# Squares from the transposed tokens, and loads issued by need, in the opening of a hybrid GLA/NSA block on Trainium2

## The chip, the cores and the metric

One Trainium2 chip, eight cores. Cores 1, 3, 5 and 7 each own 64 of the 256 tokens and do the work for them; cores 0, 2, 4 and 6 run the same program on zeros, and their row indices lie out of bounds, so that their gathers of weights move nothing. All other loads move on all eight. The metric is the device time of the slowest core, in microseconds (us).

## The reference

One block of depth 1, for 256 tokens of width 2048, all in float32.

```
h = rms_norm(x, g_mix)
z = h @ w_in          # gq gk gv gr glr nq nkv ngate mgate
log_a = log_sigmoid(glr @ w_gate + b_gate) / 16      # glr has rank 16
o_gla = rms_norm(chunked gated linear attention(gq, gk, gv, log_a)) * silu(gr)
o_nsa = gates * (compressed, selected and window attention of nq over nkv)
merged = sigmoid(mgate_a) * (o_gla @ w_proj_gla) + sigmoid(mgate_b) * (o_nsa @ w_proj_nsa)
x = x + merged @ w_out
h = rms_norm(x, g_ffn)
x = x + (silu(h @ w_ffn_gate) * (h @ w_ffn_up)) @ w_ffn_down
out = rms_norm(x, g_final)
```

The opening computes, for every token, the root of the mean of its squares (`rs`), and `h` without that root, which is multiplied in later: `h = x * g_mix`, times `rs` at the eviction.

## The kernel before

**Stream of weights.** All weights come as blocks of 128 x 2048 float32 (1 MB). GpSimd issues one gather (`ring <- wstream`, L436) for each, in a fixed order, into a ring of 8 slots (10 later on); the last 178 blocks come as 89 pairs (`double <- wpairs`, L458) into 8 double slots. A slot is gathered again when TensorE has counted up `block_done` for the block that was in it. The first eight slots are cleared ahead of their gather, half by GpSimd (L423), half by VectorE (L1164).

**Order of the work on TensorE.** 32 key/value steps (four steps, or blocks, for each of eight units: gk0, gk1, kc, vc, ks, kw, vs, vw) with own blocks between them: `kv 0, own 0, kv 1, own 1, ...`, one own block for each of the first six steps and about three for each later one; from step 20 a compression block too. After the steps come the attention over keys, the projections, the feed-forward part. What is done after a step is written out by hand in `after_step` on TensorE, and as `if s == n` in the loops of ScalarE and VectorE.

**A key/value block** (`kv_block`, L582) uses three products for float32 accuracy: w_hi*h_hi, w_hi*h_lo, w_lo*h_hi. ScalarE makes w_hi (`split`, L930), VectorE w_lo = w - w_hi (L1211), each in two halves; the buffers of the halves are free again when TensorE is through with the half before. h_hi and h_lo are made in four quarters, each quarter in the step whose k tiles it holds: ScalarE h_hi = x_T * g_mix (`upper_parts`, L897), VectorE h_lo (`lower_parts`, L1176). Step s < 4 needs quarter s. x_T, the transposed tokens (2 MB in four quarters of 0.5 MB), lies where h_lo is written. An own block (`own_block`, L553) multiplies h_own_T, the core's own 64 tokens transposed, after VectorE has put g_mix into it (`own_gains`, L1184).

**The loads on SP's queue**, before: row_index, par, x_T quarter 0, [quarter 0 landed] quarter 1, own_T, [kv 0 landed] quarters 2 and 3, x_in (the own tokens, 0.5 MB), const_first, h_tok (all tokens by rows, 2 x 1 MB, L406), ws, w_gate, const_rest, gains, w2. GpSimd waits for quarter 1 of x_T before it issues the second gather.

**Squares.** After split 2, ScalarE squares x_in (L904) and both halves of h_tok (L909) and sums along the row into `sumsq`. TensorE sums the own tokens' over groups after step 2 (`own_sum`, L504); VectorE and ScalarE form `rs` at step 3 (`roots_in`), TensorE spreads it as a row (`root_row`, L622) and multiplies `h` by the 16 low-rank columns of ws (`low_rank`, L612: 16 k tiles, each with h_hi and h_lo). h_tok is read once more, by `gla_mix` from step 14 on.

Of the kernel before, what the change touches and what calls it, by code (L numbers as in the profile page):

```python
# [25 lines left out]
ALU = mybir.AluOpType  # L26
# [47 lines left out]
Q = 32  # L74
# [9 lines left out]
def unit_table():  # L84
# [4 lines left out]
    for n in range(FFN):  # L89
# [35 lines left out]
CONSTS = dict(ident=P, same_token=P, causal_bias=SEQ, cmp_bias=STRIDE, cmp_valid=STRIDE, gla_mask=NT * GLA_HEADS * T,  # L125
              own_slice=OWNERS, chunk_before=NCH, chunk_upto=NCH)
FIRST = CONSTS["ident"] + CONSTS["same_token"]
# [78 lines left out]
def build(nc, wstream, wpairs, x_all, x_rows, own_rows, x_own, rows, consts, params, wsmall, w_gate, w2, out_gains, out):  # L206
    with ExitStack() as ctx:
# [48 lines left out]
        x_in = at("x_in", (P, U, COL), R_GATE_A)  # L256
        x_T = at("x_T", (P, KT, SEQ), R_H + 16 * K)
# [24 lines left out]
        square_junk = at("square_junk", (P, D), R_LOG)  # L282
        own_junk = at("own_junk", (P, U * COL), R_B)
# [16 lines left out]
        def late(name, *shape):  # L300
# [28 lines left out]
        names = """const_landed rows_landed own_T_landed xT_landed0 xT_landed1 xT_landed2 xT_landed3 own_ready h_lo_ready xres_landed pool_zeroed dve_zeroed par_landed x_landed0 x_landed1 xown_landed ws_landed gate_landed  # L329
# [3 lines left out]
            hi_ready lo_ready kv_half_done h_hi_ready lr_hi_ready lr_lo_ready sumsq_in ms_ready root_ready rs_ready  # L333
# [58 lines left out]
        def _(sp):  # L392
# [17 lines left out]
            sp.dma_start(gains_sb[:, :], out_gains).then_inc(S["gains_landed"], 16)  # L410
            sp.dma_start(w2_sb[:, :, :, :], w2).then_inc(S["w2_landed"], 16)
# [9 lines left out]
        def _(pool):  # L421
# [42 lines left out]
        def _(pe):  # L464
# [138 lines left out]
            def low_rank():  # L603


                pe.wait_ge(S["ws_landed"], 16)
# [256 lines left out]
        def _(act):  # L863
# [147 lines left out]
            for s in range(STEPS):  # L1011
# [3 lines left out]
                if s == 2:  # L1015
                    squares()
# [618 lines left out]
```

## Time and profile before

| | us |
|---|---|
| median of 3 runs | 870.77 |
| the runs | 866.09, 870.77, 911.86 |
| the profiled execution | 866.42 |
| its span on core 7, the slowest | 864.6 |
| spans of cores 1, 3, 5 | 862.0, 862.7, 863.1 |
| TensorE busy | 769.5 (89%) |
| VectorE, ScalarE, GpSimd busy | 197.1, 142.7, 237.6 |
| DMA | 331.81 MB, mean 384 GB/s |

The profile is of core 7. Busy time is a sum over all stages; a chain of waits follows back, from the last instruction, what each one waited for.

### The profile page before, as it was taken

The numbers are of one execution on the slowest core, as the hardware profiler recorded it, in microseconds if no ns is written. First come the engines' busy times: TensorE is split into PE (matmuls) and PEld (weight loads), VectorE is DVE, ScalarE is ACT, GpSimd is POOL, SyncE is SP. The second block draws the span as 40 slices with busy tenths as digits, with TensorE's granted clock in tenths as the row PEclk, the third lists the DMA queues.
The fourth block names the chain that finished last, engine by engine and source line by source line (L and its number), as shares of the span: only waits on it lengthen the run. The fifth ranks groups of instructions, "written<-read, shape, count | busy, mean of one in ns | idle before, by whom it ended". The sixth has DMA issues, their size and how long they took to land.

```text
span 864.6 us, 9578 instructions; the slowest of 8 cores (774.8 to 864.6 us)
## 1 busy us (share of the span) xinstructions
PE 769.5 (89%) x4186; PEld 395.3 (46%) x4186; DVE 197.1 (23%) x300; ACT 142.7 (17%) x214; POOL 237.6 (27%) x231
## 2 busy tenths in 40 slices
PE   6499999999999999999999999977877777877775
PEld 4377766667666765555444333322222223422221
DVE  6243662422253122222244010100000000000001
ACT  3262523121202112232242000200000000000000
POOL 4431333422243344353301222222212121211200
PEclk9699999999999999999999999999999999999999
DMA  8995699988679999999999999999999999999994
GB/s 225 385 405 197 262 354 360 362 330 328 242 314 368 401 409 418 415 378 426 420 431 430 400 430 431 431 428 433 431 429 434 428 434 428 431 429 431 431 431 200
DMA packets 34180, 331.81 MB, mean 384 GB/s; under 512 B 4053, under 2 KB 4181, under 8 KB 5850
## 3 DMA queue, kind: packets, MB, share of 16 engines
q0 software_dynamic: 31536, 322.98, 90.6%
q1 hardware_dynamic: 2602, 8.22, 3.0%
q8 instruction: 33, 0.54, 0.2%
q14 instruction: 9, 0.07, 0.0%
HBM read 330.66 MB, written 0.52 MB: 383 GB/s over the span
## 4 chain that ended last, share of the span: by engine, by line
PE 61%; DMA 34%; ACT 2%; DVE 1%; issue 1%; POOL 0%; SPq 0%; DVEq 0%; POOLq 0%; ACTq 0%
DMA double<-wpairs,row_index 31%; PE bank L553 31%; PE bank L582 15%; PE bank L574 5%; DMA ring<-wstream,row_index 2%; PE bank L686 2%; PE bank L597 2%; DMA x_T<-x_rows 1%; PE bank L749 1%; PE bank L497 1%; PE bank L724 1%; PE bank L734 0%; PE bank L673 0%; PE bank L612 0%; PE bank L746 0%
## 5 line engine op out<-in xcount | busy, mean ns | idle before, releaser
L436 POOL DMA_INDIRECT ring<-wstream,row_index x130 | 141.5, 1089 | 254.5 <-PE bank L582 148.0
L553 PE MATMUL bank<-double,f_T 128*64 128x512 f32 (+1 forms) x768 | 161.6, 562 | 42.3 <-DMA double<-wpairs,row_index 42.3
L458 POOL DMA_INDIRECT double<-wpairs,row_index x89 | 87.8, 986 | 328.2 <-PE bank L553 318.6
L553 PE MATMUL bank<-ring,h_own_T 128*64 128x512 f32 x576 | 131.7, 603 | 6.3 <-DMA ring<-wstream,row_index 6.3
L582 PE MATMUL bank<-h_hi,w_hi 128*128 128x256 f32 x384 | 113.4, 295 | 9.2 <-DVE w_lo L1211 9.2
L553 PEld LDWEIGHTS bank<-double,f_T 128*64 128x64 f32 x768 | 53.4, 136 | 145.9 <-issue 87.7
L1211 DVE TENSOR_TENSOR w_lo<-ring,w_hi 128x1024 fp32r<-128x1024 f32 x64 | 77.1, 1224 | 187.0 <-ACT w_hi L930 187.0
L582 PE MATMUL bank<-h_lo,w_hi 128*128 128x256 f32 x384 | 110.5, 288 | 0.0
L582 PE MATMUL bank<-h_hi,w_lo 128*128 128x256 f32 x384 | 110.3, 287 | 0.0
L930 ACT ACTIVATE w_hi<-ring 128x1024 fp32r<-128x1024 f32 x64 | 66.2, 1054 | 262.5 <-PE bank L582 145.6
L553 PE MATMUL bank<-double,act_T 128*64 128x512 f32 x352 | 80.6, 599 | 25.0 <-DMA double<-wpairs,row_index 24.9
L582 PEld LDWEIGHTS bank<-h_hi,w_hi 128*128 128x128 f32 x384 | 75.5, 197 | 19.1 <-issue 18.9
L582 PEld LDWEIGHTS bank<-h_lo,w_hi 128*128 128x128 f32 x384 | 75.6, 197 | 0.1
L582 PEld LDWEIGHTS bank<-h_hi,w_lo 128*128 128x128 f32 x384 | 75.5, 197 | 0.0
L553 PEld LDWEIGHTS bank<-ring,h_own_T 128*64 128x64 f32 x576 | 39.2, 138 | 77.7 <-issue 74.8
L553 PEld LDWEIGHTS bank<-double,act_T 128*64 128x64 f32 x352 | 23.4, 136 | 81.4 <-DMA double<-wpairs,row_index 42.1
L1092 ACT ACTIVATE ffn_gate<-bank,rs 128x512 f32<-128x512 f32 (+1 forms) x6 | 3.9, 652 | 178.2 <-PE bank L553 178.1
L553 PE MATMUL bank<-ring,u_T 128*64 128x512 f32 x128 | 28.7, 596 | 0.0
L553 PE MATMUL bank<-double,m_T 128*64 128x512 f32 x128 | 28.1, 594 | 0.0
L553 PE MATMUL bank<-double,on_T 128*64 128x512 f32 x128 | 27.9, 594 | 0.0
L553 PE MATMUL bank<-double,og_T 128*64 128x512 f32 x112 | 27.1, 605 | 0.0
L574 PE MATMUL bank<-w_hi,h_hi 128*128 128x512 f32 x64 | 25.8, 404 | 0.0
(175 smaller groups left out, 506.3 us busy)
## 6 DMA issues: line engine op xcount, KB each, us to landing
ring<-wstream,row_index POOLq DMA_INDIRECT x130, 8.8
x_T<-x_rows SPq DMA_DIRECT2D x4, 512.0 KB, 6.3
h_tok<-x_all SPq DMA_DIRECT2D x2, 1024.0 KB, 19.5
double<-wpairs,row_index POOLq DMA_INDIRECT x89, 34.3
h_own_T<-own_rows SPq DMA_DIRECT2D x1, 512.0 KB, 8.0
x_in<-x_own SPq DMA_DIRECT2D x1, 512.0 KB, 8.8
ws<-wsmall SPq DMA_DIRECT2D x1, 512.0 KB, 24.8
w_gate_sb<-w_gate SPq DMA_DIRECT2D x1, 512.0 KB, 28.8
```

Of the source, the lines that this page charges most:

```text
L436: nc.gpsimd.indirect_dma_start(ring[PLACES[n][0]][:, :], None, stream_rows, bass.IndirectOffsetOnAxis(ap=row_index[:, 0:1], axis=0), eleme ...
L458: nc.gpsimd.indirect_dma_start(double[d][:, :], None, pair_rows, bass.IndirectOffsetOnAxis(ap=row_index[:, 0:1], axis=0), element_offset=m ...
L497: end = nc.tensor.transpose(bank[:, i * P:(i + 1) * P], st[:, i * P:(i + 1) * P], ident[:, :])
L553: end = nc.tensor.matmul(acc_of(name)[j * T:(j + 1) * T, 0:width], stationary(name, k, j), w[:, i * width:(i + 1) * width], start=k == 0 a ...
L574: end = nc.tensor.matmul(pair[t][:, :], h[:, k, rows], w[half][:, cols], start=k == 0 and m == 0, stop=k == KT - 1 and m == 2)
L582: end = nc.tensor.matmul(o, w[half][:, cols], h[:, k, :], start=k == 0 and f % 2 == 0 and m == 0, stop=k == KT - 1 and f % 2 == 1 and m == 2)
L597: end = nc.tensor.matmul(bank[n * HALF:n * HALF + NC4, 0:CMP_HIDDEN], flat[n][:, l, :, :].rearrange("p h j -> p (h j)"), w[:, (4 * n + i) ...
L686: end = nc.tensor.matmul(bank[:, i * SEQ:(i + 1) * SEQ], h_tok[:, t, k * P:(k + 1) * P], attn[:, t, :], start=t == 0, stop=t == NT - 1)
L724: nc.tensor.matmul(pair[0][:, :], q, ksw_T[:, :, g, :], start=True, stop=True)
L749: end = nc.tensor.matmul(o, vsw[:, n, t, g * HD:(g + 1) * HD], p_T[i % 2][:, n, t, :], start=False, stop=n == 1 and t == NT - 1)
L930: nc.scalar.activation(w_hi[half][:, :], part, ACT.Copy).then_inc(S["hi_ready"], 1)
L1211: nc.vector.tensor_tensor(w_lo[half][:, :], part, f32(w_hi[half][:, :]), ALU.subtract).then_inc(S["lo_ready"], 1)
```

## The change

- Each quarter of x_T is squared by ScalarE as it stands (`squares(c)`, after split c) into `sq`. VectorE folds the 16 k tiles into one (`fold`, `fold_rest`) and picks the own tokens with own_slice. TensorE sums over the partitions with a column of ones (`token_sums`, after step 3): two columns for all tokens, one for the own ones.
- x_in is not loaded at the opening, and its square and that of h_tok go. x_T gets a place of its own (where h_tok comes later), so it lives on after h_lo.
- SP's order: quarter 0, [kv 0 landed] own_T, quarter 1, [kv 1 landed] quarters 2 and 3, [kv 2 landed] const_first (with own_slice in it), ws, w_gate, const_rest, gains, [h_lo, squares and low rank done] h_tok, w2. `gla_mix` waits for h_tok.
- GpSimd no longer waits for quarter 1.
- `low_rank` multiplies x_T itself, with g_mix put into ws by VectorE (`low_rank_gains`): 16 products instead of 32.
- Roots, low rank, decay gates and what follows them up to log_decays come one step later.

```diff
@@ sync @@
-            for c in range(4):
-                if c == 1:
-                    sp.wait_ge(S["xT_landed0"], 16)
-                if c == 2:
-                    sp.dma_start(h_own_T[:, :, :], own_rows).then_inc(S["own_T_landed"], 16)
-                    sp.wait_ge(S[f"landed{PLACES[PLACE['kv', 0]][0]}"], 16)
-                sp.dma_start(x_T[:, 4 * c:4 * c + 4, :], x_rows[c]).then_inc(S[f"xT_landed{c}"], 16)
-            sp.dma_start(x_in[:, :, :], x_own).then_inc(S["xown_landed"], 16)
+            quarter(0)
+            wait_block(PLACE["kv", 0])
+            sp.dma_start(h_own_T[:, :, :], own_rows).then_inc(S["own_T_landed"], 16)
+            quarter(1)
+            wait_block(PLACE["kv", 1])
+            quarter(2)
+            quarter(3)
+            wait_block(PLACE["kv", 2])
             sp.dma_start(const_first[:, :], consts[:, 0:FIRST]).then_inc(S["const_landed"], 16)
-            for t in range(NT):
-                sp.dma_start(h_tok[:, t, :], x_all[t]).then_inc(S[f"x_landed{t}"], 16)
             sp.dma_start(ws[:, :, :], wsmall).then_inc(S["ws_landed"], 16)
...
+            sp.wait_ge(S["h_lo_ready"], KV_BLOCKS)
+            sp.wait_ge(S["squares_ready"], 4)
+            wait_tp(sp, "glr")
+            for t in range(NT):
+                sp.dma_start(h_tok[:, t, :], x_all[t]).then_inc(S[f"x_landed{t}"], 16)
@@ gpsimd @@
             for n in range(SLOTS):
-                if n == 1:
-                    pool.wait_ge(S["xT_landed1"], 16)
                 gather(n)
@@ tensor @@
                 for k in range(KT):
                     rows = slice(k % 4 * Q, (k % 4 + 1) * Q)
-                    for h in (h_hi, h_lo):
-                        end = nc.tensor.matmul(bank[rows, 0:SEQ], ws[:, k, 0:Q], f32(h[:, k, :]),
-                                               start=k < 4 and h is h_hi, stop=k >= KT - 4 and h is h_lo)
+                    end = nc.tensor.matmul(bank[rows, 0:SEQ], ws[:, k, 0:Q], x_T[:, k, :], start=k < 4,
+                                           stop=k >= KT - 4)
...
+            def token_sums():
+
+                pe.wait_ge(S["ones_ready"], 1)
+                pe.wait_ge(S["folded"], 1)
+                bank = take_tp("sum_in")
+                parts = [sq[:, 0, t * P:(t + 1) * P] for t in range(NT)] + [sq_own[:, :, :].rearrange("p j t -> p (j t)")]
+                for c, part in enumerate(parts):
+                    end = nc.tensor.matmul(bank[:, c:c + 1], part, ones[:, 0:1], start=True, stop=True)
+                end.then_inc(S["tp_ready"], 1)
...
-            after_step = {2: own_sum, 3: root_row_and_low_rank, 4: decay_gates(0, 1), 5: decays_and_branches,
+            after_step = {3: token_sums, 4: root_row_and_low_rank, 5: decay_gates(0, 1), 6: decays_and_branches,
@@ scalar @@
+            def squares(c):
+
+                part = slice(4 * c, 4 * c + 4)
+                nc.scalar.activation(sq[:, part, :], x_T[:, part, :], ACT.Square).then_inc(S["squares_ready"], 1)
...
-                if s == 2:
-                    squares()
-                if s == 3:
+                if s < KV_BLOCKS:
+                    squares(s)
+                if s == 4:
                     roots_in()
@@ vector @@
+            def fold(c):
+
+                dve.wait_ge(S["squares_ready"], c + 1)
+                step(nc.vector.tensor_tensor(sq[:, 0:4, :], sq[:, 0:4, :], sq[:, 4 * c:4 * c + 4, :], ALU.add))
+
+            def fold_rest():
+
+                step(nc.vector.tensor_tensor(sq[:, 0:2, :], sq[:, 0:2, :], sq[:, 2:4, :], ALU.add))
+                step(nc.vector.tensor_tensor(sq[:, 0, :], sq[:, 0, :], sq[:, 1, :], ALU.add))
+                dve.wait_ge(S["const_landed"], 16)
...
+            def low_rank_gains():
+
+                dve.wait_ge(S["ws_landed"], 16)
+                g = gains(C_GMIX).rearrange("p (k a) -> p k a", a=1).broadcast_to([P, KT, GATE_RANK])
+                nc.vector.tensor_tensor(ws[:, :, 0:GATE_RANK], ws[:, :, 0:GATE_RANK], g, ALU.mult).then_inc(S["ws_ready"], 1)
...
+                if s == 2:
+                    fold(1)
                 if s == 3:
+                    fold(2)
+                    fold(3)
+                    fold_rest()
+                    low_rank_gains()
+                if s == 4:
                     roots_in()
-                if s == 4:
+                if s == 5:
                     low_rank()
```

## Rows read from the trace of the kernel before

**Rows 1.** The cores, span and mean granted TensorE clock.

```profile
core 5: 863.1 us, clock 0.987
...
core 7: 864.6 us, clock 0.986
```

**Rows 2.** The page, DMA's busy share in 40 slices, in tenths.

```profile
DMA  8995699988679999999999999999999999999994
```

**Rows 3.** Core 7 in stretches: length, busy PE PEld DVE ACT POOL, clock, DMA, GB/s.

```profile
90.00:100.00 10.00, 10.00 (x67) 6.79 (x68) 3.39 (x4) 8.75 (x7) 2.49 (x3) 1.00 0.39 139
...
220.00:240.00 20.00, 20.00 (x114) 12.27 (x111) 5.06 (x5) 3.60 (x4) 6.92 (x7) 1.00 0.69 263
...
600.00:700.00 100.00, 76.87 (x340) 23.77 (x340) 4.95 (x7) 1.38 (x2) 20.61 (x21) 1.00 1.01 431
```

**Rows 4.** Chain of waits of core 7: start us, us, what.

```profile
17.73 16.05 DMA ring<-wstream,row_index
...
36.26 8.70 PE bank L582 x48
...
47.17 2.01 ACT square_junk L909 x2
...
55.86 5.99 PE bank L582 x48
61.84 1.87 PE bank L553 x8
...
64.35 3.66 PE bank L612 x64
...
549.17 31.63 DMA double<-wpairs,row_index
```

**Rows 5.** Timeline of core 7, first 22 us: start, us, engine, what [idle before].

```profile
4.02 1.13 POOL L436 DMA_INDIRECT ring<-wstream,row_index  x1 [1.47 <-DVE ring L1164]
...
7.17 1.71 ACT L897 ACTIVATE h_hi<-x_T,par 128x256 fp32r<-128x256 f32 x4 [2.22 <-DMA x_T<-x_rows]
...
9.89 1.54 DVE L1176 SCALAR_TENSOR_TENSOR h_lo<-x_T,par,h_hi 128x256 fp32r<-128x256 f32 x4
...
11.43 2.00 ACT L930 ACTIVATE w_hi<-ring 128x1024 fp32r<-128x1024 f32 x2 [2.56 <-DMA ring<-wstream,row_index]
...
14.63 1.12 POOL L436 DMA_INDIRECT ring<-wstream,row_index  x1 [9.48 <-DMA x_T<-x_rows]
...
21.10 0.28 PE L582 MATMUL bank<-h_hi,w_lo 128*128 128x256 f32 x1
```

**Rows 6.** Stretches of 2 us of core 7, columns as in rows 3.

```profile
16.00:18.00 2.00, 2.00 (x12) 2.00 (x11) 2.00 (x5) 0.00 (x0) 1.84 (x2) 0.50 0.88 326
...
32.00:34.00 2.00, 0.00 (x0) 0.00 (x0) 0.00 (x0) 0.20 (x1) 0.99 (x1) 0.50 1.01 424
```

**Rows 7.** VectorE and TensorE operations of core 7.

```profile
L1211 DVE TENSOR_TENSOR w_lo<-ring,w_hi 128x1024 fp32r<-128x1024 f32 x64 | 77.1, 1224 | 187.0 <-ACT w_hi L930 187.0
...
54.55 0.38 PE L504 MATMUL bank<-sumsq,const_first 128*128 128x1 f32 x2
...
144.05 0.88 DVE L1280 SCALAR_TENSOR_TENSOR q_dec<-bank,q_dec 128x128 f32<-128x128 f32 x4
```

**Rows 8.** DMA queues in 36 to 45, and x_T's time to landing.

```profile
q0 software_dynamic: 361, 2.68, 70.8%
q1 hardware_dynamic: 354, 1.11, 30.6%
...
x_T<-x_rows SPq DMA_DIRECT2D x4, 512.0 KB, 6.3
```

**Rows 9.** Core 6, GB/s in 40 slices of 1.5 us.

```profile
GB/s 0 76 91 213 6 44 298 292 284 320 352 215 326 339 317 352 312 323 310 285 42 0 0 0 0 0 0 0 0 0 0 0 0 11 0 0 0 0 0 0
```

**Rows 10.** Chain of waits of core 5.

```profile
34.56 7.86 PE bank L582 x48
...
53.32 5.99 PE bank L582 x48
```

More of the change, by code:

```diff
@@ L281, in build @@
         h_tok = at("h_tok", (P, NT, D), R_X)
-        square_junk = at("square_junk", (P, D), R_LOG)
-        own_junk = at("own_junk", (P, U * COL), R_B)
+        x_T = at("x_T", (P, KT, SEQ), R_X)
+        sq = at("sq", (P, KT, SEQ), R_GK)
+        sq_own = at("sq_own", (P, J, T), R_HID)
         gk_T = at("gk_T", (P, GF, SEQ), R_GK)
@@ L395, in _, with quarter, wait_block @@
             sp.dma_start(par[:, :], params).then_inc(S["par_landed"], 16)
-            for c in range(4):
-                if c == 1:
-                    sp.wait_ge(S["xT_landed0"], 16)
-                if c == 2:
-                    sp.dma_start(h_own_T[:, :, :], own_rows).then_inc(S["own_T_landed"], 16)
-                    sp.wait_ge(S[f"landed{PLACES[PLACE['kv', 0]][0]}"], 16)
-                sp.dma_start(x_T[:, 4 * c:4 * c + 4, :], x_rows[c]).then_inc(S[f"xT_landed{c}"], 16)
-            sp.dma_start(x_in[:, :, :], x_own).then_inc(S["xown_landed"], 16)
+            def quarter(c):
+                sp.dma_start(x_T[:, 4 * c:4 * c + 4, :], x_rows[c]).then_inc(S[f"xT_landed{c}"], 16)
+            def wait_block(n):
+                slot, held, _ = PLACES[n]
+                sp.wait_ge(S[f"landed{slot}"], 16 * (held + 1))
+            quarter(0)
[6 more added lines that the diff above has]
+            wait_block(PLACE["kv", 2])
             sp.dma_start(const_first[:, :], consts[:, 0:FIRST]).then_inc(S["const_landed"], 16)
-            for t in range(NT):
-                sp.dma_start(h_tok[:, t, :], x_all[t]).then_inc(S[f"x_landed{t}"], 16)
             sp.dma_start(ws[:, :, :], wsmall).then_inc(S["ws_landed"], 16)
@@ L899, in upper_parts @@
                 end.then_inc(S["h_hi_ready"], 1)
-            def squares():
-                act.wait_ge(S["xown_landed"], 16)
-                nc.scalar.activation(own_junk[:, :], x_in[:, :, :].rearrange("p u c -> p (u c)"), ACT.Square,
-                                     accum_out=sumsq[:, 2:3]).then_inc(S["sumsq_in"], 1)
-                for t in range(NT):
-                    act.wait_ge(S[f"x_landed{t}"], 16)
-                    act.wait_ge(S["sumsq_in"], t + 1)
-                    nc.scalar.activation(square_junk[:, :], h_tok[:, t, :], ACT.Square,
-                                         accum_out=sumsq[:, t:t + 1]).then_inc(S["sumsq_in"], 1)
+            def squares(c):
+                part = slice(4 * c, 4 * c + 4)
+                nc.scalar.activation(sq[:, part, :], x_T[:, part, :], ACT.Square).then_inc(S["squares_ready"], 1)
             def roots_in():
                 act.wait_ge(S["ms_in_ready"], 1)
+                act.wait_ge(*tp_stored("sum_in"))
                 root(slice(0, 3))
@@ L1178, in lower_parts @@
                 ins.then_inc(S["h_lo_ready"], 1)
+            def fold(c):
[5 more added lines that the diff above has]
+                dve.wait_ge(S["const_landed"], 16)
+                own = const["own_slice"]
+                for i in range(OWNERS):
+                    part = sq[:, 0:1, i * T:(i + 1) * T].broadcast_to([P, J, T])
+                    if i == 0:
+                        ins = nc.vector.tensor_scalar(sq_own[:, :, :], part, own[:, 0:1], None, ALU.mult)
+                    else:
+                        ins = nc.vector.scalar_tensor_tensor(sq_own[:, :, :], part, own[:, i:i + 1], sq_own[:, :, :],
+                                                             ALU.mult, ALU.add)
+                    if i < OWNERS - 1:
+                        step(ins)
+                ins.then_inc(S["folded"], 1)
+            def low_rank_gains():
+                dve.wait_ge(S["ws_landed"], 16)
+                g = gains(C_GMIX).rearrange("p (k a) -> p k a", a=1).broadcast_to([P, KT, GATE_RANK])
+                nc.vector.tensor_tensor(ws[:, :, 0:GATE_RANK], ws[:, :, 0:GATE_RANK], g, ALU.mult).then_inc(S["ws_ready"], 1)
             def own_gains():
@@ L1188, in roots_in @@
                 wait_tp(dve, "sum_in")
-                mean(slice(2, 3), tp_bank("sum_in")[:, 0:1], D).then_inc(tp_stored("sum_in")[0], 1)
-                dve.wait_ge(S["sumsq_in"], 1 + NT)
-                mean(slice(0, 2), sumsq[:, 0:2], D).then_inc(S["ms_in_ready"], 1)
+                mean(slice(0, 2), tp_bank("sum_in")[:, 0:2], D).then_inc(S["ms_in_ready"], 1)
+                mean(slice(2, 3), tp_bank("sum_in")[:, 2:3], D).then_inc(tp_stored("sum_in")[0], 1)
                 reciprocal_root(slice(0, 3))
```

35 lines of the change are left out of this document (14 added, 21 removed).

## The prediction

> **What bounds the kernel now.** I read five views in this order: spans of the cores, the page's strip of slices, stretches of 10 to 100 us, the chain of waits, and the timeline of the first 60 us. The spans say who counts: the working cores 1, 3, 5 and 7 [rows 1]. The strip of DMA shows two regimes [rows 2]. From slice 13 (260 us) on the 16 DMA engines are full to the end: 431 GB/s in 600 to 700, with TensorE only 77% busy [rows 3]. The chain there stands on a pair of blocks in flight for 31.6 us, and seven such steps follow it [rows 4]. Nothing that TensorE saves behind that point is worth anything. Ahead of it the DMA is not full: share 0.39 in 90 to 100 and 0.69 in 220 to 240 while TensorE is busy the whole time [rows 3]. There the DMA waits for ring slots, and slots come free as TensorE finishes blocks. So the end is: the time at which TensorE has worked off the key/value steps, plus a tail of fixed bytes at a fixed rate. A microsecond that TensorE gains before about 260 us moves the tail forward by a microsecond.
>
> What TensorE loses ahead of 68 us is then the whole matter. In the chain [rows 4] it waits 16.05 us for a gather (issued at 17.73), works the second key/value block in 8.70 us where a later one takes 5.99, and is held again at 47 to 56 us, when ScalarE squares h_tok before it makes the last quarter of h_hi. The timeline gives the causes [rows 5]. The gather for the first own block waited 9.48 us, until 14.63, for a quarter of x_T. Everything behind it on GpSimd's queue, ring clears included, slid with it. ScalarE and VectorE were ready much earlier. In 16 to 18 and in 32 to 34 the granted clock is 0.50, the lower level of 1.2 GHz; TensorE had been idle before each [rows 6].
>
> **The change, part by part.**
> The *gathers*. Without the wait, own block 0 is issued right behind the first, at about 5.4 (4.02 + 1.13 + a gap), and the following ones with their clears by about 8.5, 10, 11, 14, 17 and 18.5. Issue no longer limits; bytes do.
>
> The *first block*. q0 of x_T lands about 7.2 as before. The gather of kv 0 has no second quarter beside it and lands some 0.5 to 1 us earlier than 11.43, but VectorE ends h_lo only at 11.43 (9.89 + 1.54) [rows 5] and needs 1.22 for w_lo [rows 7]: kv 0 starts at 13.0 instead of 13.9. Its own 7.5 us (its last matmul begins at 21.10 [rows 5]), with the low clock in them [rows 6], I leave: end 20.4.
>
> The *second quarter of x_T*. This is the price of the change. It was issued at about 7.2; now own_T and it are issued only when kv 0 has landed, at about 10.7, and meet a queue of gathers. What they get is the disputed number. In 36 to 45, small rows of SP moved 1.11 MB beside 2.68 MB of gathers, a 30% share [rows 8]. With a third, from 12.0 on, the 1.05 MB of own_T and quarter 1 end after 3.15 MB in all. The rate is about 300 GB/s and not 425 because the idle core of the pair loads too: it moves 280 to 350 GB/s until about 31 us [rows 9], and when it stops the working core goes to 424 [rows 6]. It will still load in this stretch, so 3.15 MB take 10 us and quarter 1 lands at 22 to 23. Bounds from rows: 6.3 us to land, the median of x_T before [rows 8], gives 17.5; behind all eight gathers it is about 33. I take 22.5, nearest to the 30% row. The Trainium skill (DMA: Bandwidth & Descriptors, section Queues, rings and completion order) says that a DMA engine turns from one queue to the next only after a whole packet of several descriptors. If a packet here held an engine's whole part of one load, own_T and quarter 1 would alternate with gathers one for one, quarter 1 would land some 1.5 us earlier, and the sum below would be 853.5.
>
> The quarter then needs h_hi 1.71, h_lo 1.54 and w_lo 1.22 with small gaps, 4.7 us in all [rows 5, 7]: kv 1 starts at 27.2, not 36.26. Own block 0 has run by then (own_T lands at about 18, plus 1.2 for its gains), so TensorE stood idle for some 5 us and I expect a low clock again. kv 1 costs between 5.94 and 8.70; I take 7.9, as core 5 shows it [rows 10]. It ends at 35.1 instead of 44.96: gain 9.9.
>
> *From there to the end of step 3.* Quarters 2 and 3 are issued at the landing of kv 1 (about 19) and land by 30, before TensorE asks. Own block 1, kv 2 and own block 2 are 1.9 + 6.0 + 1.9 as ever [rows 4]. The two squarings of h_tok and one of x_in (a square of h_tok is 2.01 us in the chain [rows 4], all three with their sums 5.2) are replaced by four squares of 128x1024, about 1.05 each, spread over four steps, beside TensorE work. kv 3 so starts at 44.8, not 55.86 [rows 4]. Gain 11.1. Removing x_in (0.5 MB) helps the idle cores' traffic too; that is inside the 300 GB/s. Constants, ws and the gate are issued at the landing of kv 2, about 27; their 1.6 MB land by 38, needed at 45.
>
> *VectorE's new work.* Three folds of 128x1024 at 1.22 (nearest row: w_lo, same size [rows 7]), two smaller ones of 0.65 and 0.4, four selections of 128x128 at 0.22 [rows 7], gains of ws 0.35, and gaps: about 6 us, of which 5 fall in one piece behind split 3. Counted from the end of kv 2, VectorE is done with split 3 at 2.3, with the folds and ws at 7.6 and with the first w_lo of kv 4 at 8.9; TensorE asks for it at 1.9 + 6.0 + 1.9 + 0.6 = 10.4. Cover 1.5 us; if it is gone, each us beyond goes to the end. Three column sums instead of two, 0.19 us each on TensorE [rows 7]: 0.6 us, now bare where the old sum lay in a stall: loss 0.6. roots, low rank and decays each come one step later; each keeps at least one block of 6 us of cover, the roots 5 us.
>
> *Low rank.* 3.66 us for 64 recorded instructions [rows 4], half of them go: gain 1.83. This stretch is bound by TensorE, so it counts.
>
> *h_tok.* 2.1 MB issued after the low rank, about 58 us, 5 us of DMA at 425 GB/s. From there to 100 us the DMA is idle about half the time [rows 3], some 17 us or more, and its reader comes at step 14. Cost 0. If that cover were gone, up to 5 us. w2 and the later x_res stand behind it on SP's queue; both are wanted after 250 us. What is queued behind SP's three new waits for landings are only the loads named.
>
> **Sum.** 11.1 - 0.6 + 1.83 = 12.3 us on core 7. Core 5 began kv 3 2.5 us earlier, yet its span is only 1.5 us shorter [rows 1, 10]; it gains 2.5 less, so core 5 and not core 7 sets the time: 863.1 - 9.8 = 853.3. The profiled execution took 866.4 for a span of 864.6, so 1.8 lies around it: 855.1. The runs shown are 866.1, 870.8 and 911.9; the profiled time is near the lowest. **Forecast 855 us**, 11 less than the profiled one.
>
> **Rivals.**
> *A, the loads get through.* Own_T and quarter 1 land in their old 6 to 8 us (17.5 to 19). For it: x_T's median of 6.3 beside other traffic [rows 8]. Against it: the 30% share. Kv 1 starts at 23, TensorE has hardly been idle, the clock stays up and kv 1 costs 5.9: 6 us more, 849.
> *B, slower than before: quarter 1 stands behind the ring.* If the gathers already queued go first, seven blocks and one refill, quarter 1 lands at 33 to 35 and kv 1 starts at 38 to 40, against 36.3. It costs 8.7 at the low clock and the stall at kv 3 and the low rank give back 2.4: 867 to 868. It decides once quarter 1 lands after 33. Against it: in 36 to 45 SP's bytes moved while gathers were queued [rows 8].
> *C, VectorE late.* Folds run longer, or wait for ws or constants behind the SP queue, and kv 4 starts 3 to 5 us late: 859. Against it: 1.5 us of cover and a landing at 38.
> *D, the gain does not reach the end.* The refills keep the DMA at 0.8 to 0.9 in slices 6 to 10 [rows 2]; if the DMA became the bound there because it has 12 us less, TensorE would wait. Steps of 11.2 us ask 4.2 MB, 373 GB/s of 430, and x_in's and h_tok's bytes moved to where it idles, so I think not; with h_tok's 5 us and the even core's beside it uncovered, 862.
>
> **How the numbers follow.** Forecast 0.52, A 0.22, B 0.04, C 0.12, D 0.10. The range of 8 in 10 takes the forecast with its own spread (quarter 1 at 21 to 25, kv 1 at 5.9 to 8.7: 851 to 859), most of A and C: 848 to 862. A measurement of this kernel tells about 2% from no change, 17 us; only A and the best of the forecast reach it: faster 0.27, same 0.70, slower 0.03.
>
> **What the profile after would show.** kv 0 at 13.0; own block 0 at about 20.5 without a wait; quarter 1 landing at 22 to 23 and kv 1 at 27; a clock of 0.5 in 28 to 32; no squares between the splits of kv 2 and kv 3 longer than 1.1; kv 3 at 45; low rank 1.8 us; h_tok landing at 60 to 68 with DMA share near 1 there alone; all later stretches as before, 11 to 12 us earlier. I would be wrong if quarter 1 lands far from 22.5, or if kv 4 waits for w_lo.

## The result, and the profile after

The changed kernel takes 857.4 us (median of 4 runs, 857.2 to 858.4). Against runs of the kernel before on the same chip the ratio is 0.9875, with a 95% interval of 0.9828 to 0.9922; in a later set of runs, beside many more of the kernel before, it was 0.9893 (0.9871 to 0.9916). Some executions of every kernel are some per cent longer at a lower granted clock (of the kernel before, 911.9 and one more of 912.6), and medians and ratios in this document leave those out. Forecast were 855 us and a range of 848 to 862. So the kernel is 1.1 to 1.25% faster, a difference that the repeated runs do tell from no change; the prediction had said that only 2% could be told. The profiled execution took 857.46 for a span of 855.7.

The spans, which answer to [rows 1], and the DMA's strip, which answers to [rows 2]:

```profile
core 5: 855.7 us, clock 0.992
...
core 7: 855.6 us, clock 0.991
```

```profile
DMA  8978799896889999999999999999999999999994
```

Core 5 gained 7.4 us, core 7 gained 9.0. Core 5 is now the slowest, as forecast, but by 0.1 us only; in two of the four runs it is core 7. From slice 13 on the strip is what it was: full to the end.

The chain of core 7, the same places as in [rows 4] (L590 is a key/value block, L774 the new column sums, L629 the row of roots, L619 the low rank):

```profile
12.31 11.84 DMA x_T<-x_rows
...
28.87 8.55 PE bank L590 x48
...
39.28 5.94 PE bank L590 x48
...
47.09 5.94 PE bank L590 x48
...
54.90 0.76 PE bank L774 x6
55.66 5.85 PE bank L590 x48
...
63.37 0.64 PE bank L629 x4
64.01 1.86 PE bank L619 x32
65.88 5.94 PE bank L590 x48
...
539.26 32.30 DMA double<-wpairs,row_index
```

The 16.05 us for a gather are gone. In their place TensorE waits for the second quarter of x_T, and kv 1 starts at 28.87 instead of 36.26. kv 3 starts at 47.09 instead of 55.86, right behind own block 2; nothing holds it. The low rank is 1.86 instead of 3.66. The first wait for a pair of blocks is at 539.26 instead of 549.17: 9.9 us earlier, which is what kv 7 gained too (90.73 against 100.66 in the chains).

The timeline of core 5, start and length, shows who made kv 1 wait. On SP's queue and GpSimd's (as in [rows 5]):

```profile
5.42 0.99 POOL L446 DMA_INDIRECT ring<-wstream,row_index  x1 [0.27 <-issue]
```

```profile
10.97 0.33 SPq L405 DMA_DIRECT2D h_own_T<-own_rows  x1
11.34 6.80 SPq L396 DMA_DIRECT2D x_T<-x_rows  x3
```

On ScalarE, VectorE and TensorE:

```profile
23.50 1.70 ACT L910 ACTIVATE h_hi<-x_T,par 128x256 fp32r<-128x256 f32 x4 [9.57 <-DMA x_T<-x_rows]
```

```profile
19.74 1.23 DVE L1219 TENSOR_TENSOR h_own_T<-h_own_T,par 128x1024 f32<-128x1024 f32 x1 [5.31 <-DMA h_own_T<-own_rows]
```

```profile
21.02 1.94 PE L561 MATMUL bank<-ring,h_own_T 128*64 128x512 f32 x8 [1.60 <-DVE h_own_T L1219]
28.20 0.55 PE L590 MATMUL bank<-h_hi,w_hi 128*128 128x256 f32 x1 [5.24 <-DVE w_lo L1245]
```

Own_T was used 8.8 us and quarter 1 some 12 us after they were issued. TensorE stood for 5.24 us, and the first products of kv 1 last 0.55: that is the lower clock, as in the stretch of 28 to 30 (the last three columns are the granted clock, the DMA's share and GB/s, as in [rows 6]):

```profile
14.00:16.00 2.00, 2.00 (x19) 2.00 (x18) 0.43 (x1) 0.00 (x0) 1.84 (x3) 1.00 0.99 403
...
28.00:30.00 2.00, 1.80 (x8) 1.83 (x9) 1.51 (x3) 1.65 (x5) 0.00 (x0) 0.50 0.89 328
```

Which queue moved what, packets and MB, on core 5: first 12.4 to 14, then 18 to 20 (q0 are the gathers, q1 SP's loads, as in [rows 8]):

```profile
q0 software_dynamic: 79, 0.54, 90.1%
```

```profile
q0 software_dynamic: 85, 0.59, 70.3%
q1 hardware_dynamic: 79, 0.26, 32.0%
```

In the first stretch SP's loads, issued at 11 and 11.3, have not moved a byte: there is no row of q1. Their first packet starts at 14.8. In the second, packets of the two queues alternate one for one: put end to end by their starts and lengths, the packets of 15.2 to 20 us make 16 chains, in which almost every packet of one queue follows one of the other. Since a packet of x_T is half as long, SP gets a third of the bytes. Core 6, the idle core beside core 7, as in [rows 9], now loads in short bursts:

```profile
GB/s 0 66 87 200 33 0 137 352 208 3 68 314 290 28 7 184 337 327 230 3 0 0 0 0 0 0 11 5 0 0 0 0 0 0 0 0 11 82 257 360
```

### The profile page after: what moved, and what is told of

Same layout as the page of the kernel before. It is cut to its first block, busy times and chain, and to the rows that moved or that the text cites. A ratio compares the mean times of both kernels' runs of the same rounds, so it can differ in the third digit from the quotient of the medians.

```text
span 855.7 us, 9534 instructions; the slowest of 8 cores (763.6 to 855.7 us)
## 1 busy us (share of the span) xinstructions
PE 767.2 (90%) x4158; PEld 392.6 (46%) x4158; DVE 203.5 (24%) x310; ACT 141.3 (17%) x212; POOL 240.9 (28%) x231
## 4 chain that ended last, share of the span: by engine, by line
PE 62%; DMA 34%; DVE 1%; issue 1%; ACT 1%; DVEq 0%; POOLq 0%; SPq 0%; ACTq 0%
DMA double<-wpairs,row_index 32%; PE bank L561 32%; PE bank L590 16%; PE bank L582 5%; PE bank L694 2%; PE bank L605 2%; DMA x_T<-x_rows 1%; PE bank L757 1%; PE bank L732 1%; DMA ring<-wstream,row_index 1%; PE bank L505 1%; PE bank L742 0%; PE bank L680 0%; PE bank L754 0%; PE bank L652 0%
## 5 line engine op out<-in xcount | busy, mean ns | idle before, releaser
L446 POOL DMA_INDIRECT ring<-wstream,row_index x130 | 144.4, 1111 | 240.8 <-PE bank L590 139.8
L561 PE MATMUL bank<-ring,h_own_T 128*64 128x512 f32 x576 | 129.9, 597 | 1.6 <-DVE h_own_T L1219 1.6
L561 PEld LDWEIGHTS bank<-double,f_T 128*64 128x64 f32 x768 | 53.3, 136 | 147.5 <-issue 87.8
L590 PE MATMUL bank<-h_hi,w_hi 128*128 128x256 f32 x384 | 112.5, 293 | 7.5 <-DVE w_lo L1245 7.5
L590 PE MATMUL bank<-h_lo,w_hi 128*128 128x256 f32 x384 | 109.6, 285 | 0.0
L590 PE MATMUL bank<-h_hi,w_lo 128*128 128x256 f32 x384 | 109.5, 285 | 0.0
L590 PEld LDWEIGHTS bank<-h_hi,w_hi 128*128 128x128 f32 x384 | 74.7, 194 | 16.5 <-issue 16.3
L590 PEld LDWEIGHTS bank<-h_lo,w_hi 128*128 128x128 f32 x384 | 74.7, 195 | 0.1
L590 PEld LDWEIGHTS bank<-h_hi,w_lo 128*128 128x128 f32 x384 | 74.6, 194 | 0.0
L1538 DVE SCALAR_TENSOR_TENSOR ffn_gate<-bank,rs,ffn_gate 128x512 f32<-128x512 f32 (+1 forms) x6 | 4.2, 706 | 95.5 <-ACT ffn_gate L1099 95.5
## 6 DMA issues: line engine op xcount, KB each, us to landing
double<-wpairs,row_index POOLq DMA_INDIRECT x89, 34.3
ws<-wsmall SPq DMA_DIRECT2D x1, 512.0 KB, 13.3
w_gate_sb<-w_gate SPq DMA_DIRECT2D x1, 512.0 KB, 16.5
```

The source lines that it names most:

```text
L446: nc.gpsimd.indirect_dma_start(ring[PLACES[n][0]][:, :], None, stream_rows, bass.IndirectOffsetOnAxis(ap=row_index[:, 0:1], axis=0), eleme ...
L561: end = nc.tensor.matmul(acc_of(name)[j * T:(j + 1) * T, 0:width], stationary(name, k, j), w[:, i * width:(i + 1) * width], start=k == 0 a ...
L590: end = nc.tensor.matmul(o, w[half][:, cols], h[:, k, :], start=k == 0 and f % 2 == 0 and m == 0, stop=k == KT - 1 and f % 2 == 1 and m == 2)
```

## The experiments

The table gives, for each kernel, the start of kv 7 and the span, each as the mean of the four working cores of its profile, the ratio to the kernel before on its chip, and the median time.

| kernel | kv 7 | span | span less kv 7 | ratio (95%) | median, us |
|---|---|---|---|---|---|
| before | 98.8 | 863.1 | 764.3 | 1 | 868.4 |
| after | 90.4 | 855.4 | 765.0 | 0.9875 (0.9828 to 0.9922) | 857.4 |
| e12 after, again | 90.4 | 854.9 | 764.5 | 0.9893 (0.9871 to 0.9916) | 857.6 |
| e1 before, no wait | 102.5 | 868.5 | 766.0 | 1.0131 (1.0085 to 1.0177) | 878.0 |
| e14 before, squares later | 97.0 | 861.9 | 764.9 | 0.9981 (0.9958 to 1.0004) | 865.1 |
| e9 both | 91.6 | 855.5 | 763.9 | 0.9921 (0.9904 to 0.9939) | 859.4 |
| e2 after, wait back | 94.5 | 861.4 | 766.9 | 0.9985 (0.9954 to 1.0015) | 866.5 |
| e3 quarter 1 at once | 85.6 | 850.8 | 765.2 | 0.9884 (0.9802 to 0.9965) | 853.7 |
| e8 quarter 1 at landing | 86.2 | 850.7 | 764.5 | 0.9846 (0.9825 to 0.9867) | 854.0 |
| e13 quarter 1 ahead of own_T | 86.5 | 850.9 | 764.4 | 0.9905 (0.9868 to 0.9942) | 856.1 |
| e4 filled | 88.7 | 853.1 | 764.4 | 0.9908 (0.9866 to 0.995) | 856.3 |
| e10 two quarters earlier | 84.7 | 849.5 | 764.8 | 0.9837 (0.9815 to 0.986) | 852.6 |
| e11 old low rank | 92.2 | 857.2 | 765.0 | 0.9955 (0.9929 to 0.9981) | 861.8 |
| e5 more bytes | 89.8 | 854.2 | 764.4 | 0.9912 (0.988 to 0.9943) | 859.1 |
| e6 repeat early | 95.8 | 861.3 | 765.5 | 1.0008 (0.9969 to 1.0047) | 865.8 |
| e7 repeat late | 90.8 | 855.5 | 764.7 | 0.9903 (0.9881 to 0.9924) | 858.1 |

The fourth column is the finding that carries the others: whatever is done to the opening, the rest takes 764 to 767 us on the mean of the four cores. A time is that of the slowest core, so it can lie above the mean span by more than kv 7 explains: in e1, e2 and e6 one core alone took 769 to 774 us behind its kv 7 (see the end).

**Where the bound lies: e6 and e7.** e6 makes the low-rank product four times, e7 one transposition of the feed-forward part nine times more.

```diff
-                for k in range(KT):
+                for k in [*range(KT)] * 4:
```

> The changed kernel with the low-rank product made four times over (the last one counts), 5.6 us more of TensorE at about 64 us. Theory (what TensorE gains or loses before about 260 us moves the end one for one): kv 5 and all that follows come 5.6 us later, the first wait for a pair of blocks at 545 instead of 539, time 863. Rival (the DMA's bytes bound the whole and TensorE's lead only fills the ring): the end stays at 857 to 858.

```diff
                     pe.wait_ge(*acc_stored(f"fu{n}"))
+                    if n == 0:
+                        bank = take_tp("act0")
+                        for i in [*range(4)] * 9:
+                            nc.tensor.transpose(bank[:, i * P:(i + 1) * P], act_st[:, i * P:(i + 1) * P], ident[:, :])
```

> The changed kernel with one transposition of the feed-forward part (at about 500 us) made nine times more, some 5.3 us more of TensorE. Theory: the DMA engines are full there and 39 us ahead of TensorE; TensorE meets the first wait for a pair 5 us later and the end stays within 1 us of 857. Rival (TensorE is the bound up to 540 us): 862 to 863.

The spans of the working cores, e6 and then e7:

```profile
core 1: 861.4 us, clock 0.990
...
core 3: 860.2 us, clock 0.986
...
core 5: 859.3 us, clock 0.992
...
core 7: 864.1 us, clock 0.991
```

```profile
core 1: 855.7 us, clock 0.992
...
core 3: 855.1 us, clock 0.994
...
core 5: 856.4 us, clock 0.991
...
core 7: 854.6 us, clock 0.995
```

5.6 us of TensorE at 64 us cost 5.4 us at kv 7 and 5.9 us of mean span. The median, 865.8, is 2.8 above the 863 expected, and core 7 alone ends late in the profile. The transpositions of e7 did not run where its text says: on all four cores they stand at 572 to 574 us and take 4.1 us, not 5.3 at about 500. Core 7:

```profile
538.80 31.77 DMA double<-wpairs,row_index
...
572.55 4.08 PE bank L841 x36
...
579.74 29.73 DMA double<-wpairs,row_index
```

The next wait for a pair is 29.73 us, where the changed kernel has 34.28, so the wait took them in, and they cost 0.1 us of mean span. The first step of the prediction stands in this form: one for one at 64 us, nothing behind the first wait for a pair (539 us). What a microsecond is worth between the two, and that the border lies at about 260 us, no run tests.

**The wait alone: e1.**

```diff
             for n in range(SLOTS):
-                if n == 1:
-                    pool.wait_ge(S["xT_landed1"], 16)
                 gather(n)
```

> The kernel before without GpSimd's wait for quarter 1 of x_T; all loads, squares and the low rank as before. Theory (the wait on GpSimd is the largest single cause, loads by need a smaller one): own block 0 starts at about 21.5, the gather of kv 1 lands at about 25 beside SP's loads, kv 1 starts at about 27 to 28 and still costs 8 at the low clock; kv 3 still waits 1.3 us for the squares of h_tok; kv 7 starts 7 to 8 us earlier than in the kernel before (93 against 100.7), time 859. Rival (the bytes of x_in and h_tok in the opening are the cause, not the wait): the gathers are issued early but land as late as before, kv 1 at 33 or later, time 864 to 866.

My theory fell here: the kernel got slower, by 1.3% (median 878.0). ScalarE of core 7:

```profile
45.19 1.91 ACT L907 ACTIVATE square_junk<-h_tok 128x2048 f32<-128x2048 f32 x1 [6.60 <-DMA h_tok<-x_all]
...
50.11 1.91 ACT L907 ACTIVATE square_junk<-h_tok 128x2048 f32<-128x2048 f32 x1 [2.92 <-DMA h_tok<-x_all]
...
52.02 1.69 ACT L895 ACTIVATE h_hi<-x_T,par 128x256 fp32r<-128x256 f32 x4
```

and TensorE:

```profile
56.69 0.55 PE L580 MATMUL bank<-h_hi,w_hi 128*128 128x256 f32 x1 [14.54 <-DVE w_lo L1209]
```

The early gathers did what was expected (kv 1 at 26.0, kv 2 at 34.0). But they took the DMA's time from h_tok, which now landed at 45 and 50 us, and its squares stand on ScalarE ahead of the last quarter of h_hi. In the kernel before they had landed at 31 and 36, long before their squares. TensorE waited 14.54 us for kv 3, where it had waited about 1 before, and worked it at the lower clock. On the mean of the four cores kv 3 starts 1.7 us later than in the kernel before and takes 1.9 us more, which is the loss of 3.7 at kv 7.

**The order of the squares: e14 and e9.** Both keep x_in, h_tok, their loads and the old low rank. Squares go behind split 3, and roots, low rank, gates and what hangs on them come a step later; e14 keeps GpSimd's wait, e9 has it removed.

```diff
                 split(s)
-                if s == 2:
+                if s == 3:
                     squares()
-                if s == 3:
+                if s == 4:
                     roots_in()
...
-            after_step = {2: own_sum, 3: root_row_and_low_rank, 4: decay_gates(0, 1), 5: decays_and_branches,
+            after_step = {3: own_sum, 4: root_row_and_low_rank, 5: decay_gates(0, 1), 6: decays_and_branches,
```

> The kernel before with the squares of x_in and h_tok after split 3 and roots, low rank and decay gates a step later, and with GpSimd's wait for quarter 1 kept: the fourth cell beside the kernel before, the wait removed alone, and both. Theory (each part gives almost nothing without the other: the late gathers hold kv 1 at 35, and the squares are then only 1.3 us in the way): kv 3 1.2 us earlier, h_tok has landed at 36 and holds nothing, kv 7 1 us earlier, 865. Rival (the order on ScalarE is worth its 7 to 14 us by itself): 855 to 859.

> The kernel before without GpSimd's wait, and with the squares of x_in and h_tok after split 3 instead of split 2 and roots, low rank and decay gates one step later as in the changed kernel; the loads, their order and the low rank stay as before. Theory (removing the wait alone loses because h_tok, pushed back by the freed gathers to 50 us, stands on ScalarE ahead of the last quarter of h_hi; the order there is the fault, not the bytes): kv 1 at 26, kv 2 at 34, kv 3 at 42 to 45 instead of 56.7, roots at 57 in time for step 4; kv 7 at 89 to 92, time 855 to 858, as good as the whole change within 2 us. Rival (the 2.6 MB themselves hold the gathers back): kv 3's gather lands after 48, time 862 or more.

e14 gives 1.8 us at kv 7 (median 865.1), e1 loses 3.7, both together gain 7.2 (median 859.4; ratio 0.9921). The parts do not add: the order is worth 1.8 us at kv 7 with the wait and 10.9 without it. e9's time is 1.4 us above its range, since the squares now hold kv 4, on core 5 by the second half of h_tok:

```profile
50.67 1.91 ACT L907 ACTIVATE square_junk<-h_tok 128x2048 f32<-128x2048 f32 x1 [2.93 <-DMA h_tok<-x_all]
```

Taking the squares from x_T is then another way to the same end: worth 1.2 us at kv 7 beyond e9, less than the 1.8 of its low rank. But the two kernels differ on the way there. e9 still issues quarter 1 at the landing of quarter 0 and starts kv 3 at 42.0 to 43.5, some 4 us ahead of the changed kernel (46.2 to 47.0); it loses them again at kv 4, where h_tok's squares stand. With the quarter that early and the squares from x_T (e8 below) kv 7 starts at 86.2 against e9's 91.6. So the new squares are worth 5.4 us, low rank and SP's order included, once the quarter is not late.

**The wait put back: e2.**

```diff
             for n in range(SLOTS):
+                if n == 1:
+                    pool.wait_ge(S["xT_landed1"], 16)
                 gather(n)
```

> The changed kernel with GpSimd's wait for quarter 1 put back. Quarter 1 is now issued at the landing of kv 0, so GpSimd stands from 5 to about 17, and the gathers with their clears follow. Theory: quarter 1 lands early (about 17, nothing beside it but own_T and the idle core), kv 1's gather is issued at about 20 and lands at 25 to 26, kv 1 starts at about 28 to 29 like in the changed kernel, but the ring is behind: kv 2 and kv 3 wait for their gathers by 1 to 3 us each; time 858 to 862. Rival (the removed wait is what the gain consists of): all of it is lost, 866.

The chain of its core 7, the DMA's part:

```profile
11.24 4.30 DMA x_T<-x_rows
...
19.31 7.39 DMA ring<-wstream,row_index
26.73 10.05 DMA x_T<-x_rows
```

With own_T ahead of it and no gather beside them, quarter 1 lands 4.3 us after its issue. But kv 1's gather is issued at 19.3, quarter 2 waits for its landing, and kv 2 starts at 41.5 instead of 39.3. kv 7 is 4.1 us late, which is about half of the gain. The median is 866.5 and the ratio 0.9985 (0.9954 to 1.0015), so by the time of the slowest core the rival's 866 came out and none of the gain is left. In the profile core 5 alone ended at 868.9, the others at 858.1 to 859.4, within the 858 to 862 that I expected; why core 5 is late no run shows.

**The bytes: e5.** 2.1 MB more on every core, behind the gains on SP's queue.

```diff
             sp.dma_start(gains_sb[:, :], out_gains).then_inc(S["gains_landed"], 16)
+            for t in range(NT):
+                sp.dma_start(spare[:, t, :], x_all[t]).then_inc(S["spare_landed"], 16)
```

> The changed kernel with 2.1 MB more loaded in the opening, on all eight cores, behind the gains on SP's queue, into memory that is free then; nothing waits for them before step 7. Theory (it is the place of h_tok's squares ahead of h_hi and not its bytes that cost): the idle cores' share takes rate from the gathers in 18 to 30, kv 1 comes 0 to 2 us later, all else is covered: 857 to 859.5. Rival (bytes bound the opening): 2.1 MB at 425 GB/s are 5 us, 862 or more.

Median 859.1, ratio 0.9912 beside 0.9893 of e12 with overlapping intervals; kv 7 of cores 1, 5 and 7 is 0.9 us later on the mean. Core 3 was 5 us earlier (kv 1 at 24.8): there the gathers ran short at 12 to 13.5 us, and own_T's first packet moved 1.6 us after its issue. So 0 to 2 us, as the theory had it. The added loads stand behind the gains, later than x_in and h_tok stood in the kernel before, so what bytes cost at that earlier place is not shown.

**The late quarter: e3, e8 and e13.**

```diff
             quarter(0)
-            wait_block(PLACE["kv", 0])
-            sp.dma_start(h_own_T[:, :, :], own_rows).then_inc(S["own_T_landed"], 16)
             quarter(1)
+            sp.dma_start(h_own_T[:, :, :], own_rows).then_inc(S["own_T_landed"], 16)
             wait_block(PLACE["kv", 1])
```

> The changed kernel with quarter 1 and own_T issued right behind quarter 0, not after the landing of kv 0. Theory (kv 1 waits for the late quarter and nothing else): quarter 1 lands at 12 to 14, kv 0 by 1 to 2 us later (13), kv 1's gather at 19 to 20, kv 1 starts at about 21.5 right behind own block 0 with little idle time and at the full clock: it ends at about 28 instead of 37. The limit is then the landing of the gathers of kv 2 and kv 3 (27 and 33): 6 to 9 us less than the changed kernel, 849 to 851. Rival (bytes bound the opening, so that what one load gains another loses): kv 0 starts 3 us later and kv 2 and kv 3 wait for their gathers; the time stays within 2 us of 857.

kv 0 paid more than expected: it starts at 15.2 to 18.6 (13.3 to 14.4 in the changed kernel) and takes 7.2 to 8.6 us (6.0 to 7.5). kv 7 is still 4.8 us earlier; median 853.7, above the 849 to 851 expected. The interval of its ratio is wide and overlaps that of the changed kernel.

```diff
             quarter(0)
-            wait_block(PLACE["kv", 0])
-            sp.dma_start(h_own_T[:, :, :], own_rows).then_inc(S["own_T_landed"], 16)
+            sp.wait_ge(S["xT_landed0"], 16)
             quarter(1)
+            wait_block(PLACE["kv", 0])
+            sp.dma_start(h_own_T[:, :, :], own_rows).then_inc(S["own_T_landed"], 16)
             wait_block(PLACE["kv", 1])
```

> The changed kernel with quarter 1 issued at the landing of quarter 0 (about 7 us) as in the kernel before; own_T stays behind kv 0. Theory (of the second gather's block only quarter 1 was late; 0.5 MB ahead of kv 0's last bytes costs kv 0 little): kv 0 starts at 13 to 14.5, quarter 1 lands at 15 to 17, own_T at 19 to 20; kv 1 starts at 22.5 to 24 and runs at the full clock or nearly so, ends at 29 to 31 instead of 37; kv 2's quarter (issued at about 20) lands at 27 to 29 and holds it a little: kv 3 at 40 instead of 47, time 850 to 852. Rival (one load's gain is another's loss in a DMA that is full from 8 us on): kv 0 and own block 0 slide by what kv 1 gains, and the time stays within 2 us of 857.

The chain of its core 5, kv 1 and kv 2:

```profile
25.66 5.94 PE bank L591 x48
...
33.51 5.99 PE bank L591 x48
```

kv 0 lost nothing, kv 1 starts 2.5 to 5 us earlier and at the full clock, kv 7 is 4.2 us earlier than in the changed kernel; ratio 0.9846. The median of 854.0 is 2.0 above the 850 to 852 expected: on two cores kv 2 still waits for its quarter, by 1.9 and 3.4 us.

e13 only swaps the two loads behind kv 0.

```diff
             wait_block(PLACE["kv", 0])
+            quarter(1)
             sp.dma_start(h_own_T[:, :, :], own_rows).then_inc(S["own_T_landed"], 16)
-            quarter(1)
```

> The changed kernel with quarter 1 ahead of own_T on SP's queue, both issued at the landing of kv 0 as before. Theory (a load issued into full engines moves nothing for some 3 us and then gets one packet for each packet of the gathers): quarter 1 lands where own_T did, 8 to 9 us after the issue, at 19.5 to 20.5 instead of 23.5 to 24.2; own_T lands at 23.5 to 24 and holds own block 0, which TensorE has ahead of kv 1, until 25: kv 1 starts at 27 to 28, the time is 856 to 858. Rival (quarter 1 is slow because of its own rows or because it is the later of two loads of equal claim): it lands at 22 to 24 in either place.

Quarter 1 is used at 19.8 to 20.2 on three cores, 8 to 9 us after its issue, and own_T at 23.5 to 24.0: each has the time of its place, not of its rows. (On core 5, where the gathers ran short at 12 to 13.5 us, quarter 1 took 6 us and own_T landed at 20.) Own block 0 then ran late and right ahead of kv 1, which starts at 28.42 on core 7, as in the changed kernel (28.87), but costs 5.94 and not 8.55:

```profile
11.41 12.20 DMA h_own_T<-own_rows
...
28.42 5.94 PE bank L590 x48
```

kv 7 is 3.9 us earlier than in the changed kernel, and the median of 856.1 is within the 856 to 858 expected. The profiled execution is the fastest of the eight (855.0), and the intervals of the two ratios overlap.

**The clock: e4.**

```diff
                     own_block(o)
+                if s == 0:
+                    for _ in range(6):
+                        nc.tensor.matmul(tp[1][:, :], attn[:, 0, 0:P], attn[:, :, :].rearrange("p t q -> p (t q)"),
+                                         start=True, stop=True)
```

> The changed kernel with six products of zeros behind own block 0 (0.43 us each at the full clock if two pieces of a record are one product, 0.86 in all), to keep TensorE at work while it waits for quarter 1. They add nothing to the output. Theory (kv 1's 8.4 to 8.7 us against 5.94 come from the clock that fell while TensorE was idle): TensorE is busy until about 28, the granted clock stays at 1.00, kv 1 takes 5.9 to 6.2 and everything behind it comes 2.3 to 2.6 us earlier: 855. Rival (kv 1 is slow for another cause, such as its operands' landing or the halves of w_lo): kv 1 still takes over 8 and the time stays 857 or grows.

Core 7, the clock of 28 to 30 and kv 1 in the chain:

```profile
28.00:30.00 2.00, 2.00 (x8) 0.88 (x7) 2.00 (x3) 2.00 (x4) 0.00 (x0) 1.00 0.93 358
```

```profile
29.82 5.83 PE bank L590 x48
```

The clock stays up and kv 1 takes 5.8 to 5.9 on all cores. It starts 0.1 to 1.7 us later than in the changed kernel: its quarter was used at 24.0 to 25.2 instead of 23.5 to 24.2, and the products end some 0.2 us after its first w_lo. kv 7 is 1.7 us earlier on the mean. The profiled execution took 855.3, the median is 856.3; the ratio of 0.9908 does not tell the kernel from the changed one, so the gain in time is not shown beyond the profile.

**The low rank: e11.**

```diff
-                    end = nc.tensor.matmul(bank[rows, 0:SEQ], ws[:, k, 0:Q], x_T[:, k, :], start=k < 4,
-                                           stop=k >= KT - 4)
+                    for h in (h_hi, h_lo):
+                        end = nc.tensor.matmul(bank[rows, 0:SEQ], ws[:, k, 0:Q], f32(h[:, k, :]),
+                                               start=k < 4 and h is h_hi, stop=k >= KT - 4 and h is h_lo)
```

> The changed kernel with the low rank made of h_hi and h_lo again (32 products), and without the gains on ws. Theory (this stretch is bound by TensorE): the product takes 3.66 instead of 1.86 us, all that follows comes 1.8 us later, 859. Rival (hidden by the ring's lead): 857.

kv 7 is 1.8 us later, the mean span 2.3. The median is 861.8, above the 859 expected.

**A better version: e10**, beside the changed kernel itself on one chip.

```diff
             quarter(0)
+            sp.wait_ge(S["xT_landed0"], 16)
+            quarter(1)
             wait_block(PLACE["kv", 0])
             sp.dma_start(h_own_T[:, :, :], own_rows).then_inc(S["own_T_landed"], 16)
-            quarter(1)
-            wait_block(PLACE["kv", 1])
             quarter(2)
+            wait_block(PLACE["kv", 1])
             quarter(3)
...
                 kv_block(s)
+                if s == 0:
+                    for _ in range(2):
+                        nc.tensor.matmul(tp[1][:, :], attn[:, 0, 0:P], attn[:, :, :].rearrange("p t q -> p (t q)"),
+                                         start=True, stop=True)
```

> The changed kernel itself, on the chip of the next three, to compare them with. Every theory: kv 1 at 28 to 30, kv 7 at 90 to 92, 857 to 858.

> The changed kernel with quarter 1 issued at the landing of quarter 0, quarter 2 at that of kv 0 behind own_T, and two products of zeros between kv 0 and own block 0 (1.8 us, in time that TensorE waits for own_T anyway). Theory (each quarter was late because its issue waited for a landing, and a load issued into full engines begins only some 3 us later): kv 1 at 23.5 to 26 as with quarter 1 alone, quarter 2 lands at 24 to 26, kv 2 follows kv 1 without the 2 to 3.4 us of waiting, kv 7 at 82 to 84, 847 to 850. Rival (the gather of kv 1 or kv 2 gives up what the quarter takes): kv 1 slides by 2 us and the time is 852 to 853, as with quarter 1 alone.

```profile
24.76 5.98 PE bank L591 x48
...
32.61 5.94 PE bank L591 x48
...
40.42 5.94 PE bank L591 x48
```

This is core 5's chain from kv 1 to kv 3: block on block. e10 takes 852.6 (852.1 to 853.7) where the changed kernel takes 857.6 on that chip, ratio 0.9837 (0.9815 to 0.986) against 0.9893. kv 7 is 5.7 us earlier, the mean span 5.4. My range of 847 to 850 was too low by 2.6 us: kv 7 came at 84 to 85.6, not 82 to 84. The time is in the 852 to 853 of the rival, but its reason is not seen: kv 1 starts at 25.4 on the mean, 0.4 later than in e8 and not 2. That quarter 2 matters beside quarter 1 is only argued from kv 2, which no longer waits; the ratios of e8 and e10 overlap. Nor is it shown that the two products of zeros do anything, since kv 1 takes 6.0 in e8 without them.

## Why the prediction was right or wrong

*What bounds the kernel*: right as far as the runs go (e6 at 64 us, e7 at 573 us, and the fourth column of the table); the border at 260 us is untested.

*The second quarter of x_T, the disputed number*: mis-sized, and the step of the sum that failed. I put its landing at 22 to 23 and the start of kv 1 at 27.2; the second quarter was used at 23.5 to 24.2 and kv 1 started at 28.2 to 28.9. Two terms were off and partly offset each other. The share of a third was right (79 packets against 85, 0.26 MB against 0.59). The rate was not 300 GB/s: core 5 moved 399 to 434 from 14 to 26 us. Why is open. I had put the 300 down to the idle core of the pair, but by the row above core 6 moved 290 to 314 GB/s in 16.5 to 19.5 us, and core 7 beside it 426 and 399 in 16 to 18 and 18 to 20 (each core's times count from its own start). With both, 3.15 MB would have been through at 20. What I left out is that a load issued behind gathers in full engines first moves nothing: I let the bytes run from 12.0, and on core 5 the first came at 14.8, 3.8 us behind own_T's issue (3.5 to 4.0 on the four cores). In e2, where no gather was in flight, it was 0.9 to 1.0. From 14.8 on, at about 415 GB/s and with the measured share of 0.31, the two loads end at 23.1. e13 shows that the late landing belongs to the place in the queues. The reading of the Trainium skill's rule that I priced (DMA: Bandwidth & Descriptors, section Queues, rings and completion order), a packet being an engine's whole part of a load, would have landed the quarter at 21: the trace speaks against that reading, as single packets of the two queues alternate, with 3.3 KB on the mean in one and 6.9 in the other.

*kv 1 at 7.9 us*: 8.4 to 8.7 in the first profile and 7.5 to 7.7 in e12's; that the clock would fall there was right, and e4 and e13 show that the clock is the whole of it. On core 7 these two terms make up 2.3 us of the sum's 12.3; the column sums took 0.76, not 0.6. 12.3 less 2.5 leaves 9.8, and 9.9 were measured at kv 7.

*The end*: of the 9.9 us of core 7, 9.0 arrived in its span (8.2 and 7.4 on core 5). The tail of the profiles varies by that much, so this 0.9 is within what one profile shows of the tail, and its cause stays open. Forecast were 9.8 on core 5.

*The gathers*, *the first block*: issue at 5.42 as worked out. kv 0 started at 13.3 to 14.4, not 13.0; the landing of its gather (10.8 to 11.9, 10.5 to 11.9 before) gained nothing from the missing second quarter; that the second gather had taken its place is likely and not tested. Own_T was used at 19.7 to 20.5, not about 18, and own block 0 started at 21.0 to 21.8.

*VectorE*: right. The folds took 2.48 + 0.69 + 0.43 + 0.29 + 1.12 + 0.42 us in one piece on core 5, and the first w_lo of kv 4 was ready at 53.3, 1.4 us ahead of the start of kv 4 at 54.7. *Low rank*: 1.8 forecast, 1.8 measured, and again by e11. *h_tok*: nothing waited for it.

*Rivals*: B (behind the ring) did not happen. A has its mechanism shown by e8: with quarter 1 earlier the time falls to 852.5 to 855.1, not to 849. C and D did not happen.

*The chances*: this is the second step that failed. I gave 0.70 to within 2% and wrote that 17 us are about what can be told from no change. The interval was four times as fine (0.47% to either side), and the change, forecast at 11 us, is a real gain by it. To name 11 us and to call that no difference was the mistake there.

What the prediction never asked is which part makes the gain. It priced the wait's removal and the squares as terms of one sum; e1, e14 and e9 show that they are not terms: one of them alone costs 3.7 us.

## What to carry to other kernels

Where a fast stretch is bound by bytes at one rate and an earlier one by an engine, find the time from which the tail is rigid (here kv 7, with about 765 us behind it in every variant), and count only what moves that point. Before a wait is removed, ask what will land later because the transfers behind it come earlier, and whether that transfer's reader stands ahead of critical work on an in-order engine: here 2 MB needed for a small sum stood ahead of the operands of the next block, and moving the reader one step paid 10.9 us once the wait was gone. And a load that the next block needs is best issued while the engines still have room: behind full ones its first bytes moved 3.5 to 4.0 us after the issue here, and 0.9 to 1.0 where no gather was in flight.

## What the runs showed of the hardware

- A load issued while the gathers kept the 16 DMA engines 94% busy or more (core 5, 10 to 14 us) moved its first bytes 3.5 to 4.0 us after the issue, and landed 8 to 9 us after its issue for the first 0.5 MB and 12 for the second. With no gather in flight the first bytes moved after 0.9 to 1.0 us, and the second 0.5 MB landed in 4.3 (e2). In the changed kernel packets of SP's queue and of GpSimd's then alternated one for one.
- A key/value block costs 5.8 to 6.0 us at the full clock. kv 1 took 8.4 to 8.7 us in the changed kernel, where TensorE had waited 5.2 to 5.5 us ahead of it and the granted clock was 0.50 in 28 to 30, and 7.5 to 7.7 in e12 after 4.0 to 5.0 us. Six products of zeros (e4), or an own block that runs late, right ahead of it (e13), kept it at 5.8 to 6.0.
- In some profiles one working core ended 3 to 10 us after the others though its kv 7 was in line with theirs (core 5 in e1 and e2, core 7 in e6); in e1 its last pair of blocks was in flight for 40.34 us where the six before it took 34.3 to 34.7. No run tells why.
